# Filler products ahead of the four sums of x's squares, in the opening of a three-layer kernel

**Trace summary.** The page is one execution under the profiler, slowest core; times in us unless marked ns, Lnnn a source line. Parts: engine busy times, 40 slices in busy tenths (PEclk is TensorE's granted clock), DMA queues, the critical chain, the costliest instruction groups (busy, mean ns, idle before and its releaser), DMA issues.

```text
span 3313.6 us, 54389 instructions
## 1 busy us (share of the span) xinstructions
PE 3297.5 (100%) x18286; PEld 2816.6 (85%) x18286; DVE 2294.7 (69%) x3525; ACT 1519.8 (46%) x2119; POOL 2196.8 (66%) x2139
## 2 busy tenths in 40 slices
PE   9999999999999999999999999999999999999999
PEld 5888778899889997888888899889987888888998
DVE  8887685888888778714435888787878334248876
ACT  4365664433443336735533333433347445533333
POOL 6443445877768886553356888688875544468886
PEclk9999999999999999999999999999999999999999
DMA  6221553322232223331223322233223222233232
GB/s 224 89 71 64 165 183 110 114 100 100 89 115 96 101 87 104 101 122 64 76 89 105 115 101 101 76 115 111 92 89 115 90 102 71 83 95 109 102 110 99
DMA packets 94488, 343.40 MB, mean 104 GB/s; under 512 B 10609, under 2 KB 11249, under 8 KB 93954
## 3 DMA queue, kind: packets, MB, share of 16 engines
q1 hardware_dynamic: 86978, 312.11, 27.6%
q10 hardware_dynamic: 7360, 29.29, 2.7%
HBM read 335.03 MB, written 2.13 MB: 102 GB/s over the span
## 4 chain that ended last, share of the span: by engine, by line
PE 61%; POOL 19%; issue 15%; DVE 2%; ACT 1%; DVEq 1%; DMA 0%; POOLq 0%; ACTq 0%; SPq 0%
PE ps L677 18%; PE ps L679 18%; PE ps L678 18%; POOL w_lo L626 17%; POOL t_lo L626 1%; PE ps L1361 1%; PE ps L1343 1%; PE ps L844 1%; PE ps L845 1%; PE ps L846 1%; POOL w_lo L666 1%; PE ps L1352 1%; DVE arena L3180 1%; DVEq L3182 0%; ACT w_hi L1449 0%
## 5 line engine op out<-in xcount | busy, mean ns | idle before, releaser
L626 POOL TENSOR_TENSOR w_lo<-raw,w_hi 128x256 fp32r<-128x256 f32 (+1 forms) x1472 | 1316.2, 926 | 914.1 <-ACT w_hi L1449 912.3
L677 PE MATMUL ps<-a_hi,w_lo 128*128 128x512 f32 (+1 forms) x2728 | 1021.2, 374 | 0.9 <-DVE a_lo L2373 0.3
L679 PE MATMUL ps<-a_hi,w_hi 128*128 128x512 f32 (+1 forms) x2728 | 1006.9, 369 | 0.0
L678 PE MATMUL ps<-a_lo,w_hi 128*128 128x512 f32 (+1 forms) x2728 | 1006.7, 369 | 0.0
L626 POOL TENSOR_TENSOR w_lo<-arena,w_hi 128x512 fp32r<-128x512 f32 x514 | 771.0, 1526 | 180.5 <-ACT w_hi L2040 121.0
L677 PEld LDWEIGHTS ps<-a_hi,w_lo 128*128 128x128 f32 x2728 | 514.2, 188 | 100.8 <-issue 18.2
L679 PEld LDWEIGHTS ps<-a_hi,w_hi 128*128 128x128 f32 x2728 | 514.2, 188 | 87.7
L678 PEld LDWEIGHTS ps<-a_lo,w_hi 128*128 128x128 f32 x2728 | 514.6, 189 | 80.6 <-issue 0.5
L1449 ACT ACTIVATE w_hi<-raw 128x1024 fp32r<-128x1024 f32 x322 | 337.6, 1053 | 330.5 <-PE ps L679 312.1
L677 PE MATMUL ps<-b_hi,w_lo 128*128 128x512 f32 (+1 forms) x1052 | 392.6, 373 | 1.9 <-POOL w_lo L626 1.3
L678 PE MATMUL ps<-b_lo,w_hi 128*128 128x512 f32 (+1 forms) x1052 | 389.5, 370 | 0.0
(11 more groups left out here) (356 smaller groups left out, 4974.0 us busy)
## 6 DMA issues: line engine op xcount, KB each, us to landing
raw<-in_stream SPq DMA_DIRECT2D x419, 512.0 KB, 3.3
arena<-in_stream SPq DMA_DIRECT2D x148, 512.0 KB, 3.3
arena<-in_mod_w ACTq DMA_DIRECT2D x32, 512.0 KB, 4.1
arena<-in_mod_w SPq DMA_DIRECT2D x16, 512.0 KB, 11.7
arena<-arena ACTq DMA_DIRECT2D x16, 256.0 KB, 3.6
arena<-cum_rows ACTq DMA_DIRECT2D x2, 2048.0 KB, 8.1
xres<-in_x_t SPq DMA_DIRECT2D x4, 512.0 KB, 5.5
arena<-in_first SPq DMA_DIRECT2D x8, 256.0 KB, 11.8
```

Source lines behind the costliest of these rows:

```text
L626: last = pool.tensor_tensor(to[:, at], of[:, at], hi[:, at].bitcast(F32), ALU.subtract)
L677: pe.matmul(out, lo, x_hi, start=start, stop=False)
L678: pe.matmul(out, hi, x_lo, start=False, stop=False)
L679: return pe.matmul(out, hi, x_hi, start=False, stop=stop)
```

**Timings so far.**

- time, median of 3: 3315.06 us (3314.98 to 3315.11)
- the profiled execution, time and span: 3315.33 us, 3313.6 us
- TensorE matmuls busy: 3297.5 us (100%)
- VectorE, ScalarE, GpSimd busy: 2294.7, 1519.8, 2196.8 us
- granted TensorE clock, mean: 1.00

**Computes.**

```python
def rms_norm(x, g):
    xf = x.astype(jnp.float32)
    y = xf * lax.rsqrt(jnp.mean(xf * xf, axis=-1, keepdims=True) + EPS)
    return (y * g.astype(jnp.float32)).astype(x.dtype)

def first_block(x, c, mod_w, mod_b, norm1_g, w_in, ...):
    c_act = jax.nn.silu(c)
    mod = c_act @ mod_w[l] + mod_b[l]
    sh1, sc1, g1, sh2, sc2, g2 = [m[:, None, :] for m in jnp.split(mod, 6, axis=-1)]
    h = rms_norm(x, norm1_g[l]) * (1.0 + sc1) + sh1
    proj = h @ w_in[l]
...
```

**Change tried.** A helper `fill(n)` issues n products of a 128x128 matrix of ones with 256 columns of ones into bank 4, which nothing reads. Three, two, five and two of them are issued ahead of the four waits for `pair_squares`. Nothing else changes.

```diff
             last.then_inc(c_spread, 1)
+
+            def fill(n):
+                for _ in range(n):
+                    pe.matmul(ps[:, 4, 0:TOK], ones_p, ones[:, 0:TOK], start=True, stop=True)
+
             for i in range(4):
+                fill((3, 2, 5, 2)[i])
                 pe.wait_ge(pair_squares, i + 1)
                 last = pe.matmul(ps[:, 7, :], ones_p, first_sq[:, 2 * i, :], start=i == 0, stop=i == 3)
             last.then_inc(first_summed, 1)
```

**Outcome.**

| | before | after |
|---|---|---|
| median of 20 runs each | 3315.24 us (3314.66 to 3315.68) | 3319.39 us (3318.27 to 3320.96) |
| span of the profiled execution | 3313.6 us | 3318.2 us |
| TensorE matmuls busy | 3297.5 us | 3302.5 us |

What follows compares the result with a forecast made beforehand. TensorE's in-order queue was taken to bound the opening, with fillers mostly pushing the sums back by 2.9 to 4.5 us. Taking 3.1 us and some absorption downstream, it forecast 3318.2 us, range 3316.2 to 3319.8 us.

Steps and rivals of the forecast that it cites:

- The bound of the stretch: Opening: TensorE sets the pace; waits are small (0.7 us ahead of the first sum), so fillers mostly push the sums back.
- The price of a filler: Twelve fillers in TensorE's opening: each worth one 512-column pass, 0.82 to 0.94 us early, 0.46 or 0.43 us later.
- the two predicted ends: End of the last sum of x's squares: 17.9 us with quick pace from 12.7 us, 16.3 us from 9.3 us.
- the prediction's sum: Opening on TensorE: 8 + 12 = 20 passes from 6.14 us, at 0.82 us, then 0.43 us after the pace change.
- The moment of the change of pace: TensorE's opening: quick pace from about 12.7 us, or from 9.3 us if unbroken work brings it.
- the idea that unbroken work decides: TensorE's opening: unbroken work might bring the quick pace at 9.3 us, ending the last sum at 16.3 us.
- The size of the delay: End of the last sum, 13.4 us before: 2.9 to 4.5 us lost, of which 3.1 us was taken.
- some absorption: Downstream of the opening: part of the delay would be absorbed; no separate size was given.
- The other side: Opening: quick pace almost with the first filler, gaps hold the rest, last sum ends at 12.7 us: 3314.3 us, not slower.
- a microsecond at the first sum's end is about a microsecond at the end: From the first sum's end through a chain without slack to the projections at 17.25 us: a shift there reaches the kernel's end.

**Why the prediction came out as it did.**

**The main cause.** TensorE takes its instructions in order, and the twelve fillers of ones stand in it ahead of the four sums of x's squares. Nine of them stand ahead of squares that are ready; the first three begin 0.5 us before theirs and run on for 2.2 us after. The fourth pair of squares is ready at 11.5 us with the change and 11.6 us without, but what follows the last sum starts 4.11 us later. With the columns of the fillers doubled the loss grew from 4.15 to 9.8 us; with only the three ahead of the first wait it was 0.7 us, and with only the nine ahead of the others 3.0 us.

**The bound of the stretch.** The prediction said that TensorE paces the opening, that the waits to be filled are small (0.7 us ahead of the first sum and nearly none after), and that the fillers mostly push the sums back. That was right. Behind the sums ScalarE, GpSimd and ScalarE again follow without slack: from the start of the three products of ones behind the sums to that of the projections it takes 3.99 us both before and after (13.26 to 17.25, 17.37 to 21.36 us).

**The price of a filler.** Predicted: about as much as one pass of 512 columns, 0.82 to 0.94 us at the slow pace and 0.46 or 0.43 us at the quick one. Measured: three at the slow pace in 2.72 us, 0.91 us each, and five at the quick one in 2.16 us, 0.43 us each. The doubled columns took 4.29 us for five. One reading was off: 0.82 us was a mean over eight passes of the sums, the last of them already quick; a slow pass alone takes 0.86 us (weight loads of the kernel with doubled columns start at 7.87, 8.72 and 9.58 us). With it the two predicted ends move by 0.1 to 0.2 us only.

At the end of the stretch a filler costs less than its own length at the slow pace, and the prediction's sum had that right: it pushes one pass's worth of work behind the change of pace, where a pass costs 0.43 us. So an estimate from these starts is 12 x 0.43 = 5.2 us, less 0.4 us for the 0.8 us by which TensorE goes on earlier (6.05 for 6.85 us), less 0.7 us for a change of pace 1.4 us earlier than before (11.3 for 12.7 us): 4.1 us, as measured. The three fillers ahead of the first wait alone delayed the first sum by 1.9 us and the projections by 0.6 us.

**The moment of the change of pace.** The prediction had the end of the last sum at 17.9 us if the quick pace came at 12.7 us, and at 16.3 us if unbroken work brought it at 9.3 us. In the profile after it came at about 11.3 us: the four filler passes from 10.48 to 11.77 us took 1.29 us, where four such passes take 0.86 us at the quick pace and 1.72 us at half of it. Of the 20 passes from 6.05 us, (11.3 - 6.05)/0.86 = 6.1 were then done, and 13.9 at 0.43 us were left: an end at 17.3 us; the following products start at 17.37 us. The arithmetic held. The 9.3 us had no reading of a trace behind it, and what no run bears out is the idea that unbroken work decides: with the nine later fillers alone TensorE was idle 0.48 us ahead of the first sum, and the quick pace came at about 9.5 us; with the three first fillers alone it worked without a break from 6.01 us, and the quick pace came at about 12.1 us. With the change itself the work was as unbroken from 6.05 us, and it came at 11.3 us. What decides the moment stays open; each kernel has one profiled execution.

The six profiled executions, each of another kernel, have the change of pace at 9.5 to 12.7 us. The Trainium skill's page "TensorE: Matmul & The Clock Gate", Part 1, says that the chip looks at TensorE's activity in windows that run freely and do not begin with the kernel, so that the change of pace moves from run to run. The trace agrees in so far as the moment follows no order of the fillers; whether it moves between runs of one kernel no trace shows. The same part of the Trainium skill's page gives ±500 ns for that movement. The spread over these six kernels is 3.2 us, so for this opening the measured moments decide.

**The size of the delay.** This is the term that was mis-sized. From its 2.9 to 4.5 us the prediction took 3.1 us "and some absorption", and 3315.1 + 3.1 is the whole of its 3318.2 us. That is near the end of the range that stands for a quick pace at 9.3 us. With the pace change at 11.3 us, as the trace has it, the same sum gives 3.9 us (17.3 for 13.4 us). Nor was anything absorbed downstream: the projections start 4.11 us later, the matmuls that stood at 150.9 us come 4.1 us later, the span of that execution grew by 4.6 us and the median by 4.15 us. That the median's growth and the 4.11 us of one execution are so near each other is in part chance. The growth was forecast 1.05 us too small, within the stated range.

**The other side.** The kernel would not have been slower if the quick pace had come at once and the gaps had held the fillers; an end of the last sum at 12.7 us was to give 3314.3 us. Even that would not have paid as stated. With a single filler the products behind the sums started at 12.52 us and the projections 0.74 us sooner, and the kernel took 3314.96 us beside 3315.04 us (medians). In the profiled execution TensorE waited 0.89 us at about 151 us for VectorE's convolution, whose start hangs on the arrival of the modulation weights. So the step "a microsecond at the first sum's end is about a microsecond at the end" held for lateness, and failed for earliness in the one trace that shows it.

**What to carry to other kernels.**

A filler is free only as far as it fits in a wait, and in an in-order queue its length has to be set against when the data come, at the slow pace as well as at the quick one: nine of twelve stood here in front of squares that were ready, and one filler in the idle 0.7 us made no difference. What the fillers push behind a change of pace is paid at the quick pace, 0.43 us a pass here. Before shortening the head of a kernel, look for the next place where another engine's chain, started by something else, meets the one that is shortened: a wait that is zero now says that there is no loss there, not that there is room to gain.

**What the runs showed of the hardware.**

The moment of the quick pace followed neither the number of fillers nor how unbroken TensorE's work was. Worked out as above from starts of passes, it lay at about 12.7 us before, 11.3 us after, 9.5 us with nine fillers, 12.1 us with three and 11.5 us with doubled columns; with one filler it lay between 10.6 and 11.6 us. The weight loads of the kernel before show it, in its timeline of weight loads, where each of these loads starts as one pass ends and the next begins (the load at 13.27 us beside the pass at 13.26 us):

```profile
12.13 0.34 PEld L860 LDWEIGHTS ps<-arena,ones 128*128 128x128 f32 x1 [0.17 <-issue]
12.84 0.19 PEld L865 LDWEIGHTS ps<-ones 128*128 128x128 f32 x1 [0.37 <-issue]
13.27 0.19 PEld L865 LDWEIGHTS ps<-ones 128*128 128x128 f32 x1 [0.24 <-issue]
```

The steps are 0.71 us, for the pass in which the pace changes, and then 0.43 us, and a load takes 0.34 us at the slow pace and 0.19 us at the quick one. The granted clock of the same stretch shows nothing of it, as in the kernel after by windows (window, its length, TensorE busy, granted clock, DMA share, GB/s):

```profile
6.00:12.00 6.00, 6.00 (x14) 1.00 1.01 385
12.00:18.00 6.00, 6.00 (x22) 1.00 1.03 410
```

It is 1.00, the upper level of 2.4 GHz, where a pass of 512 columns takes 0.86 us as well as where it takes 0.43 us. Passes twice as long are what the lower level, 1.2 GHz, would give, but no clock record here shows that level. So at the head of a kernel the pace has to be read from the spacing of passes.

The times after also lie further apart, 2.7 us over 20 runs in place of 1.0 us. That would follow if the moment of the pace change moves between runs: with the change the whole delay is passed on, while before, an early one is stopped by VectorE at 151 us. But no run here tells it apart, as passes are seen only in the profiled executions.
